# Block 1's attention: the low parts of the pool groups are moved forward in VectorE's order

## The chip, the cores and the metric

The kernel runs on one core of a Trainium2 chip. The metric is the device time of one execution in microseconds (us). Below, the median of several executions is given, and one more execution was profiled. The engines are TensorE (PE, with its weight loads listed as PEld), VectorE (DVE), ScalarE (ACT), GpSimd (POOL) and SyncE (SP), which issues the loads.

## The reference, cut to what matters

Two transformer blocks on 512 tokens of width 1024. The first block, cut to its parts:

```python
h = rms_norm(x, norm1_g)
proj = h @ w_in                      # q, k, v (512 columns each) and u (512 columns)
a = neighbourhood_attention(rms_norm(q), rms_norm(k), v, rpb)   # 8 heads of 64
# pool: four groups g of 128 channels, windows w = 2, 4, 8, 16
mean = (csum[hi] - csum[lo]) / (hi - lo)     # over w tokens around each
p = einsum(mean - u, w_pool) * pool_scale
x = x + concat(a, p) @ w_out                 # 8 chunks of 128 input channels: 4 of heads, 4 of pool
x = x + (silu(norm(x) @ w_gate) * (norm(x) @ w_up)) @ w_down
```

The second block has windowed attention, a short convolution, gates and another feed-forward part. The change doesn't touch it.

## The kernel before, in words

All tensors lie transposed, features on the partitions and the 512 tokens along a row. A float32 product is made of three passes: each operand is split into a high part (what the matmul's input format keeps) and a low part (the rest), and TensorE multiplies high by high, high by low and low by high. `step` (its matmuls are L1514) is one chunk of 128 input features for one or two blocks of 128 outputs. The high part of an activation is written by ScalarE into `g_hi`; VectorE then computes value minus high part into `g_lo`. The weights go the same way in panels of 256 columns: ScalarE writes `w_hi` (L667), GpSimd `w_lo` (L577).

Every engine has its own instruction stream, executed in the order in which it is written, and the streams meet in semaphores. For block 1's attention all streams walk through the same numbered slots `u`, two at a time (`for u in range(0, SPAN + 1, 2)`), with 16 units (a head and two blocks of 128 queries). In slot u TensorE does the scores of units u, u+1, the value product of units u-4, u-3, and the transposes of units u-2, u-1. Beside these stand matmul steps of the rest of the input projection (slots 0 to 12) and, from slot 13, of the output projection (`OUT1_AT`). Its panel OUT1 takes the chunks in the order 0 (heads), 4 (pool), 1, 5, 2, 6, and behind the loop 7 (pool group 3) and 3 (heads 3). Its first step waits for heads 0 and for the low parts of pool groups 0 and 1 (`pool_ready` 2). Behind the loop, step 7 waits for `pool_ready` 4 and step 3 for `heads_ready` 4, in that order.

A pool group g goes through this chain:

- VectorE takes the projection block out of PSUM (`take_in`, L981), adds shifted copies g+1 times (`pool_sums`, L1195) and subtracts (`pool_means`, L1209 to L1213).
- TensorE multiplies by `w_pool` (`pool_matmul`, L1755) at the end of slot 10, 11, 14 and 17 for groups 0 to 3 (`POOL_AT`).
- ScalarE writes the high part (L788, `pool_hi`) in the same slot, behind the exponentials and normalisations of the slot's two units and behind any weight split due there.
- VectorE computes the low part (L1250) and signals `pool_ready`.

In one pass of its loop VectorE does, for an even u: the masked scores of units u and u+1 (L1133, L1139), the splits of the turned pair u-2, u-1 (`split_turned`, L1151), every fourth slot the low part of a finished chunk of heads (L1272, L1274), the inverses of the exponentials' sums (L1123), and then `beside_dve1(u)` and `beside_dve1(u + 1)`, which hold the pool sums and means. Pool sums stand at slots 8, 9, 11 (group 2: take and first sum), 12 (group 2: second and third sum), 13 (group 3: take and first sum), 14 (group 3: second and third) and 15 (group 3: fourth); means at 9, 10, 13 and 16. The low part of group g stands at the end of slot `POOL_AT`+1: slots 11, 12, 15 and 18.

Of the kernel before, what the change touches and what calls it, by code (L numbers as in the profile page):

```python
# [29 lines left out]
ALU = mybir.AluOpType  # L30
# [9 lines left out]
def two_blocks(  # L40
# [31 lines left out]
    with ExitStack() as ctx:  # L72
        def sb(name, shape, dt=F32):
            return ctx.enter_context(nc.sbuf_tensor(name, shape, dt))

        def sem(name):
            return ctx.enter_context(nc.semaphore(name))

        ps = ctx.enter_context(nc.psum_tensor("ps", [P, 8, 512], F32))
# [3 lines left out]
        g_hi = sb("g_hi", [P, KC * T], F32R)  # L83
        g_lo = sb("g_lo", [P, KC * T], F32R)
# [62 lines left out]
        def col(name, i=0):  # L147
            return vec[:, bass.ds(vec_of[name] + i, 1)]
# [122 lines left out]
        pool_hi = sem("pool_hi")  # L271
        pool_ready = sem("pool_ready")
# [33 lines left out]
        def chunk(t, k):  # L306
            return t[:, bass.ds(k * T, T)]
# [7 lines left out]
        def low_of(t):  # L315
            return t.bitcast(F32)
# [76 lines left out]
        MEANS_AT, POOL_AT = {9: 0, 10: 1, 13: 2, 16: 3}, {10: 0, 11: 1, 14: 2, 17: 3}  # L393
# [22 lines left out]
        def unit1(u):  # L416
            return 2 * (u // 4) + u % 2, ((3, 0), (1, 2))[u // 2 % 2]
# [559 lines left out]
        def _(dve):  # L977
# [73 lines left out]
            def q_take(c):  # L1051
                n, m = qk_panel(c), qk_block(c)
                dve.wait_ge(mm_done, 2 * n + m + 1)
                b = bank(n or -1, m)
                dve.tensor_tensor(inner_q(qk_chunk(c)), inner(b), inner(rs[:, :]), ALU.mult)
                dve.tensor_tensor(border_q(qk_chunk(c)), border(b), border(rs[:, :]),
                                  ALU.mult).then_inc(evacuated, 1)

            def k_take(c):
                take_in(qk_panel(c), qk_block(c), qk_panel(c), qk_chunk(c))  # L1060
# [12 lines left out]
            def qk_invert(half):  # L1073
                dve.wait_ge(qk_rooted, half)
                dve.reciprocal(qk_root[:, :], qk_root[:, :]).then_inc(qk_inverted, 1)
# [5 lines left out]
            def qk_norm(c):  # L1081
                dve.wait_ge(qk_spread, c + 1)
                dve.scalar_tensor_tensor(qk_chunk(c), qk_chunk(c), col(QK[c][0]), qk_bank(c),
                                         ALU.mult, ALU.mult).then_inc(qk_ready, 1)

            def v_take(n, m):
                if n == 5:
                    dve.wait_ge(v_ready, m + 1)
                dve.wait_ge(mm_done, 2 * n + m + 1)
                dve.tensor_tensor(v_t[:, m, 0:T].rearrange("p (j w c) -> p j w c", j=4, c=16),  # L1090
                                  by_chunk(bank(n, m)), by_chunk(rs[:, :]), ALU.mult).then_inc(evacuated, 1)
# [10 lines left out]
            def v_turn(a, quarters=range(4)):  # L1102
                dve.wait_ge(evacuated, 2 * 2 + a + 1)
                ins = turn_blocks(v1[:, :, a * P:(a + 1) * P], v_t[:, a, 0:T], quarters)
                if 3 in quarters:
                    ins.then_inc(v_ready, 1)

            def v_copy(a):
                dve.wait_ge(v_turned, a - 1)
                dve.tensor_copy(v1[:, :, a * P:(a + 1) * P],  # L1110
                                v_bank(a).rearrange("p (j c) -> p j c", j=4)).then_inc(v_ready, 1)
# [32 lines left out]
            def split_turned(u, pt, masks, apart):  # L1144


                dve.wait_ge(probs_turned, u // 2 * 2 + 2)
                if u >= 2:
                    dve.wait_ge(pv_done, u - 1)
                turned = ps[:, 6, u % 2 * 256:u % 2 * 256 + 256]  # L1150
                dve.tensor_tensor(  # L1151
                    pt[:, u % 2, :].rearrange("p (s i c) -> p s i c", s=2, i=2),
                    bass.AP(turned.tensor, turned.offset, [list(turned.ap[0]), [0, 2], [P, 2], [1, P]]),
                    masks if apart else
                    bass.AP(masks.tensor, masks.offset, [list(masks.ap[0]), list(masks.ap[1]), [0, 2], list(masks.ap[3])]),
                    ALU.mult).then_inc(pt_ready, 1)
# [23 lines left out]
            def pool_sums(g, doublings):  # L1180

                m = g % 2
                body = u_pad[:, m, PAD:PAD + T]
                if 0 in doublings:
                    n = IN1 + 6 + g // 2
                    if g >= 2:
                        dve.wait_ge(pool_mm, g - 1)
                    take_in(n, m, n, body)
                    dve.wait_ge(evacuated, 2 * n + m + 1)
                for k in doublings:  # L1190
                    d = 1 << k
                    src, n_in = (win[:, (k - 1) % 2, :], U - d + 1) if k else (u_pad[:, m, :], U)
                    if k:
                        dve.wait_ge(win_step, steps_before(g) + k)
                    dve.tensor_tensor(win[:, k % 2, 0:n_in - d], src[:, 0:n_in - d], src[:, d:n_in],  # L1195
                                      ALU.add).then_inc(win_step, 1)
# [19 lines left out]
            def steps_before(g):  # L1216
                return sum(3 + i for i in range(g))

            def beside_dve1(u):
                if u == 1:  # L1220
                    v_turn(1)
                for a in V_COPY_AT.get(u, ()):
                    v_copy(a)
                if u == min(SUMS_AT):
                    dve.memset(u_pad[:, :, 0:PAD], 0.0)
                    dve.memset(u_pad[:, :, PAD + T:U], 0.0).then_inc(pads_cleared, 1)
                    dve.wait_ge(pads_cleared, 1)
                    dve.wait_ge(edge_ready, 1)
                if u == INVERT_AT:
                    qk_invert(1)  # L1230
                for c in NORM_AT.get(u, ()):
                    qk_norm(c)
                if u == Q_TAKE_AT:
                    for c in (4, 6):
                        q_take(c)
                if u == K_TAKE_AT:
                    for c in (5, 7):
                        k_take(c)
                if u == V_TAKE_AT:
                    dve.memset(sq_sum[:, :], 0.0).then_inc(sum_cleared, 1)  # L1240
                    for m in range(2):
                        v_take(5, m)
                if u in MEANS_AT:
                    pool_means(MEANS_AT[u])
                if u in SUMS_AT:
                    pool_sums(*SUMS_AT[u])
                if u - 1 in POOL_AT:
                    g = POOL_AT[u - 1]
                    dve.wait_ge(pool_hi, g + 1)
                    dve.scalar_tensor_tensor(chunk(g_lo, 4 + g), ps[:, g, :], col("pool", g),  # L1250
                                             low_of(chunk(g_hi, 4 + g)), ALU.mult, ALU.subtract)\
                       .then_inc(pool_ready, 1)

            dve.wait_ge(mask1_ready, 1)
            parts1 = mask1[:, 2:6, :].rearrange("p (s i) c -> p s i c", s=2)
            for u in range(0, SPAN + 1, 2):
                if u < UNITS:
                    for v in (u, u + 1):
                        h, bs = unit1(v)
                        dve.wait_ge(scores_done, v + 1)  # L1260
                        if v >= 4:
                            dve.wait_ge(probs_turned, v - 3)
                        merged_scores(v, bs, p1, [bias[:, h, int(b == 0), :] for b in bs], 1.0, -4 * MASKED)
                if u == ROOTS_AT + 1:
                    root_low(1)
                if 2 <= u < UNITS + 2:
                    for v in (u - 2, u - 1):
                        split_turned(v, pt1, parts1, 0 in unit1(v)[1])
                if u >= 6 and u % 4 == 2:
                    a = (u - 6) // 4  # L1270
                    dve.wait_ge(heads_hi, a + 1)
                    dve.tensor_tensor(inner(chunk(g_lo, a)), inner_q(ps[:, 7, :]),  # L1272
                                      inner(low_of(chunk(g_hi, a))), ALU.subtract)
                    dve.tensor_tensor(border(chunk(g_lo, a)), border_q(ps[:, 7, :]),  # L1274
                                      border(low_of(chunk(g_hi, a))), ALU.subtract).then_inc(heads_ready, 1)
                if u < UNITS:
                    inverse_sums(u)
                    inverse_sums(u + 1)
                beside_dve1(u)
                beside_dve1(u + 1)  # L1280

            dve.tensor_scalar(neg_sink[:, :], sink[:, :], -1.0, None, ALU.mult).then_inc(sink_ready, 1)
# [119 lines left out]
            for u in range(0, SPAN + AFTER, 2):  # L1402
                g = UNITS + u
# [544 lines left out]
```

## Time and profile before

| | us |
|---|---|
| median of 3 runs | 1197.21 (1196.47 to 1197.65) |
| profiled execution, own time | 1196.92 |
| its span in the trace | 1195.2 |
| TensorE busy | 1185.7, 99% of the span |
| VectorE busy | 624.5, 52% |
| ScalarE busy | 484.3, 41% |
| GpSimd busy | 551.3, 46% |

The granted TensorE clock is 1.0 of full speed over the whole span. Slots 10 to 18 of block 1's attention lie between about 107 and 139 us of the span. A row of a timeline gives start, duration (of the merged run, if several instructions are merged), engine, line, operation, what it writes and reads, and in brackets the engine's idle time before it with what ended it.

### The profile page before, as it was taken

How to read it: one execution, taken by the hardware profiler on the slowest of the kernel's cores; microseconds unless marked ns; L12 is line 12 of the kernel's file. 1: busy time of each engine (PE TensorE's matmuls, PEld its weight loads, DVE VectorE, ACT ScalarE, POOL GpSimd, SP SyncE). 2: the span in 40 equal slices, each digit the busy share in tenths (PEclk: the TensorE clock that was granted, in tenths of full speed). 3: DMA queues.
4: the chain of work that ended last, by engine and by line, in shares of the span. 5: the costliest groups of instructions: out<-in, count | busy, mean ns of one | idle time of the engine just before them, and what ended most of it. 6: DMA issues, size and time to landing. Idle time of an engine off the chain costs nothing.

```text
span 1195.2 us, 17009 instructions
## 1 busy us (share of the span) xinstructions
PE 1185.7 (99%) x5777; PEld 975.0 (82%) x5777; DVE 624.5 (52%) x936; ACT 484.3 (41%) x771; POOL 551.3 (46%) x308
## 2 busy tenths in 40 slices
PE   9999999999999999999999999999999999999998
PEld 7777688888888888888777888888888888888888
DVE  5758764331244214484676255565777146632566
ACT  5454444432233213245565433434654134322444
POOL 4932244444444444464433566644444544444433
PEclk9999999999999999999999999999999999999999
DMA  8531133333333333233321333443233333333221
GB/s 212 151 88 54 54 106 99 95 98 96 98 95 96 99 95 90 73 112 106 90 62 46 106 88 105 123 123 88 73 104 106 106 98 94 89 106 98 83 66 71
DMA packets 220116, 114.78 MB, mean 96 GB/s; under 512 B 4171, under 2 KB 218913, under 8 KB 220065
## 3 DMA queue, kind: packets, MB, share of 16 engines
q1 hardware_dynamic: 219905, 113.83, 33.0%
q8 instruction: 32, 0.52, 0.2%
q10 hardware_dynamic: 160, 0.27, 0.1%
q14 instruction: 19, 0.16, 0.0%
HBM read 111.99 MB, written 2.10 MB: 95 GB/s over the span
## 4 chain that ended last, share of the span: by engine, by line
PE 95%; DVE 2%; ACT 1%; issue 1%; DMA 1%; SPq 0%; POOL 0%; ACTq 0%; DVEq 0%
PE ps L1514 89%; PE ps L1898 3%; PE ps L1700 1%; PE ps L1666 1%; DMA mid<-in_x 1%; PE ps L1844 1%; PE ps L1685 0%; DVE mid L1151 0%; DVE sq_sum L988 0%; SPq L508 0%; DVE mid L1195 0%; PE ps L1755 0%; ACT h_hi L701 0%; PE ps L1586 0%; PE ps L1578 0%
## 5 line engine op out<-in xcount | busy, mean ns | idle before, releaser
L577 POOL TENSOR_TENSOR w_lo<-w_stage,w_hi 128x1024 fp32r<-128x1024 f32 x216 | 528.6, 2454 | 617.9 <-ACT w_hi L667 617.9
L1514 PE MATMUL ps<-h_hi,w_hi 128*128 128x512 f32 x1100 | 431.5, 392 | 0.2
L1514 PE MATMUL ps<-h_hi,w_lo 128*128 128x512 f32 x1100 | 428.2, 389 | 0.0
L1514 PE MATMUL ps<-h_lo,w_hi 128*128 128x512 f32 x1100 | 428.1, 389 | 0.0
L667 ACT ACTIVATE w_hi<-w_stage 128x1024 fp32r<-128x1024 f32 x216 | 226.9, 1058 | 433.2 <-PE ps L1514 423.5
L1514 PEld LDWEIGHTS ps<-h_hi,w_hi 128*128 128x128 f32 x1100 | 206.5, 188 | 47.2 <-issue 3.9
L1514 PEld LDWEIGHTS ps<-h_hi,w_lo 128*128 128x128 f32 x1100 | 206.5, 188 | 43.5
L1514 PEld LDWEIGHTS ps<-h_lo,w_hi 128*128 128x128 f32 x1100 | 206.6, 188 | 42.6 <-issue 0.5
L981 DVE TENSOR_TENSOR mid<-ps,rs 128x512 f32<-128x512 f32 x130 | 88.4, 687 | 222.1 <-PE ps L1514 221.8
L1514 PE MATMUL ps<-g_hi,w_hi 128*128 128x512 f32 x496 | 194.0, 391 | 1.6 <-issue 0.9
L1514 PE MATMUL ps<-g_lo,w_hi 128*128 128x512 f32 x496 | 193.0, 389 | 0.0
L1514 PE MATMUL ps<-g_hi,w_lo 128*128 128x512 f32 x496 | 193.0, 389 | 0.0
L1288 DVE TENSOR_TENSOR xT<-xT,ps 128x512 f32 x56 | 38.1, 686 | 155.4 <-PE ps L1514 155.3
L1324 DVE SCALAR_TENSOR_TENSOR mid<-mid,vec 128x512 f32<-128x512 f32 x88 | 101.0, 1205 | 25.6 <-ACT mid L838 25.6
L1514 PEld LDWEIGHTS ps<-g_hi,w_hi 128*128 128x128 f32 x496 | 93.1, 188 | 22.2 <-issue 1.7
L1514 PEld LDWEIGHTS ps<-g_hi,w_lo 128*128 128x128 f32 x496 | 93.1, 188 | 19.5
L1514 PEld LDWEIGHTS ps<-g_lo,w_hi 128*128 128x128 f32 x496 | 93.1, 188 | 19.4 <-issue 0.2
L1334 DVE TENSOR_TENSOR mid<-mid 128x512 f32<-128x512 f32 x44 | 62.4, 1417 | 27.8 <-ACT mid L844 25.1
L846 ACT ACTIVATE g_hi<-mid 128x512 f32 x44 | 27.8, 632 | 74.7 <-DVE mid L1334 74.7
L844 ACT ACTIVATE mid<-mid 128x512 f32<-128x512 f32 x44 | 27.5, 625 | 72.2 <-DVE mid L1324 72.2
L1336 DVE TENSOR_TENSOR g_lo<-mid,g_hi 128x512 f32 x44 | 31.6, 718 | 43.9 <-ACT g_hi L846 43.9
L988 DVE TENSOR_TENSOR sq_sum<-sq_sum,sq 128x512 f32<-128x512 f32 x24 | 40.6, 1691 | 0.0
(194 smaller groups left out, 802.1 us busy)
## 6 DMA issues: line engine op xcount, KB each, us to landing
w_stage<-in_w_up SPq DMA_DIRECT2D x66, 512.0 KB, 3.8
w_stage<-in_w_in SPq DMA_DIRECT2D x48, 512.0 KB, 3.9
w_stage<-in_w_down SPq DMA_DIRECT2D x32, 512.0 KB, 3.8
w_stage<-in_w_gate SPq DMA_DIRECT2D x22, 512.0 KB, 3.8
w_stage<-in_w_out SPq DMA_DIRECT2D x16, 512.0 KB, 3.8
w_stage<-in_w_down SPq DMA_DIRECT2D x16, 384.0 KB, 3.3
mid<-in_x SPq DMA_DIRECT2D x4, 512.0 KB, 5.9
w_stage<-in_w_attn_branch SPq DMA_DIRECT2D x8, 256.0 KB, 2.8
```

The costliest lines, as they stand in the source:

```text
L577: pool.tensor_tensor(w_lo[:, s, c], w_stage[:, s, c], low_of(w_hi[:, s, c]), ALU.subtract).then_inc(w_lo_ready, 1)
L667: act.activation(w_hi[:, s, c], w_stage[:, s, c], ACT.Copy).then_inc(w_hi_ready, 1)
L844: act.activation(gate, gate, ACT.Silu).then_inc(f_silu, 1)
L846: act.activation(chunk(g_hi, 2 * i + j), up, ACT.Copy).then_inc(f_hi, 1)
L981: dve.tensor_tensor(out, bank(par, m), rs[:, :], ALU.mult).then_inc(evacuated, 1)
L988: dve.tensor_tensor(sq_sum[:, :], sq_sum[:, :], squares, ALU.add).then_inc(sq_added, 1)
L1288: dve.tensor_tensor(chunk(xT, m), chunk(xT, m), bank(par, e), ALU.add).then_inc(evacuated, 1)
L1324: dve.scalar_tensor_tensor(o, f_in[:, 2 * e + j, 1 - tap:1 - tap + T], col(f"fconv{1 - tap}", c + FC * e), o, ALU.mult, ALU.add)\
L1334: dve.tensor_tensor(up, gate, up, ALU.mult).then_inc(f_prod, 1)
L1336: dve.tensor_tensor(chunk(g_lo, 2 * i + j), up, low_of(chunk(g_hi, 2 * i + j)), ALU.subtract).then_inc(f_ready, 1)
L1514: ins = pe.matmul(bank(par if banks is None else banks, m), a, b, start=first and i == 0, stop=last and i == 2)
L1898: ins = pe.matmul(o, a, b, start=j == 0 and k == 0 and i == 0, stop=stop and i == 2, skip_group_check=j == 3)
```

## The change

The low part of a pool group is taken out of `beside_dve1` into `pool_low(u)`, which VectorE now calls in two places: for an even slot u right behind the splits (so ahead of a head chunk's low part, the inverses and all of `beside_dve1(u)`), and for an odd slot u+1 between `beside_dve1(u)` and `beside_dve1(u + 1)`. The instruction, its wait and its signal are the same.

```diff
+            def pool_low(u):
+                if u - 1 in POOL_AT:
+                    g = POOL_AT[u - 1]
+                    dve.wait_ge(pool_hi, g + 1)
+                    dve.scalar_tensor_tensor(chunk(g_lo, 4 + g), ps[:, g, :], col("pool", g),
+                                             low_of(chunk(g_hi, 4 + g)), ALU.mult, ALU.subtract)\
+                       .then_inc(pool_ready, 1)
+
             def beside_dve1(u):
...
                 if u in SUMS_AT:
                     pool_sums(*SUMS_AT[u])
-                if u - 1 in POOL_AT:
-                    g = POOL_AT[u - 1]
-                    dve.wait_ge(pool_hi, g + 1)
-                    dve.scalar_tensor_tensor(chunk(g_lo, 4 + g), ps[:, g, :], col("pool", g),
-                                             low_of(chunk(g_hi, 4 + g)), ALU.mult, ALU.subtract)\
-                       .then_inc(pool_ready, 1)
...
                         split_turned(v, pt1, parts1, 0 in unit1(v)[1])
+                pool_low(u)
                 if u >= 6 and u % 4 == 2:
...
                 beside_dve1(u)
+                pool_low(u + 1)
                 beside_dve1(u + 1)
```

So group 0 (slot 11) moves ahead of the take and the first sum of group 2; group 1 (slot 12) ahead of the inverses of units 12 and 13 and two sums of group 2; group 2 (slot 15) ahead of the fourth sum of group 3; group 3 (slot 18) ahead of the low part of head chunk 3.

## Rows read from the trace of the kernel before

**Rows 1.** The page: busy time of each engine.
```profile
PE 1185.7 (99%) x5777; PEld 975.0 (82%) x5777; DVE 624.5 (52%) x936; ACT 484.3 (41%) x771; POOL 551.3 (46%) x308
```

**Rows 2.** Waits, 90 to 142 us: us in total, times, longest.
```profile
PEld ps L1514 <- DVE g_lo L1250: 1.1, 1, 1.1
PEld ps L1755 <- DVE mid L1213: 0.6, 1, 0.6
```

**Rows 3.** TensorE's timeline, the places where it stands or could.
```profile
123.06 0.47 PE L1514 MATMUL ps<-g_hi,w_hi 128*128 128x512 f32 x1 [0.92 <-issue]
...
135.26 1.12 PE L1755 MATMUL ps<-mid,w_pool_sb 128*128 128x512 f32 x2
...
138.59 0.40 PE L1514 MATMUL ps<-g_hi,w_lo 128*128 128x512 f32 x1
139.64 0.50 PE L1514 MATMUL ps<-g_hi,w_hi 128*128 128x512 f32 x1 [0.65 <-DVE g_lo L1250]
```

**Rows 4.** VectorE's timeline, slot 11 and the start of slot 12.
```profile
115.21 0.68 DVE L981 TENSOR_TENSOR mid<-ps,rs 128x512 f32<-128x512 f32 x1
...
117.23 0.75 DVE L1250 SCALAR_TENSOR_TENSOR g_lo<-ps,vec,g_hi 128x512 fp32r<-128x512 f32 x1 [0.60 <-ACT g_hi L788]
118.03 0.30 DVE L1133 COPY_PREDICATED ps<-mask,ps 128x128 f32<-128x128 int32 x1
```

**Rows 5.** ScalarE's timeline, slots 10 and 11: the high parts of groups 0, 1.
```profile
116.53 1.47 ACT L788 ACTIVATE g_hi<-ps,vec 128x512 fp32r<-128x512 f32 x2
```

**Rows 6.** GpSimd's timeline, 106 to 140 us: all that starts there.
```profile
116.70 2.38 POOL L577 TENSOR_TENSOR w_lo<-w_stage,w_hi 128x1024 fp32r<-128x1024 f32 x1 [8.96 <-ACT w_hi L667]
123.36 2.70 POOL L577 TENSOR_TENSOR w_lo<-w_stage,w_hi 128x1024 fp32r<-128x1024 f32 x1 [4.29 <-ACT w_hi L667]
```

**Rows 7.** VectorE's timeline, slots 12 and 13 and the start of 14.
```profile
120.74 0.22 DVE L1123 RECIPROCAL inv_sum<-exp_sum 128x2 f32<-128x2 f32 x2
120.87 1.43 DVE L1195 TENSOR_TENSOR mid<-mid 128x525 f32<-128x525 f32 x2
122.21 0.74 DVE L1250 SCALAR_TENSOR_TENSOR g_lo<-ps,vec,g_hi 128x512 fp32r<-128x512 f32 x1
122.87 0.17 DVE L1209 TENSOR_TENSOR edge<-mid,inv_edge 128x16 f32<-128x16 f32 x1
...
123.75 0.68 DVE L981 TENSOR_TENSOR mid<-ps,rs 128x512 f32<-128x512 f32 x1
124.47 2.16 DVE L1195 TENSOR_TENSOR mid<-mid 128x527 f32<-128x527 f32 x1
126.55 0.41 DVE L1133 COPY_PREDICATED ps<-mask,ps 128x256 f32<-128x256 int32 x1
```

**Rows 8.** ScalarE's timeline, slot 12.
```profile
120.93 1.28 ACT L770 ACTIVATE mid<-mid,inv_sum 128x128 f32<-128x128 f32 x4 [0.36 <-DVE inv_sum L1123]
122.23 1.06 ACT L667 ACTIVATE w_hi<-w_stage 128x1024 fp32r<-128x1024 f32 x1
```

**Rows 9.** VectorE's timeline, slots 14 to 18.
```profile
130.31 2.16 DVE L1195 TENSOR_TENSOR mid<-mid 128x525 f32<-128x525 f32 x3
132.39 0.74 DVE L1250 SCALAR_TENSOR_TENSOR g_lo<-ps,vec,g_hi 128x512 fp32r<-128x512 f32 x1
133.05 1.28 DVE L1151 TENSOR_TENSOR mid<-ps,mask 128x512 f32<-128x512 f32 x2
134.24 0.16 DVE L1209 TENSOR_TENSOR edge<-mid,inv_edge 128x16 f32<-128x16 f32 x1
...
138.17 0.56 DVE L1272 TENSOR_TENSOR g_lo<-ps,g_hi 128x384 fp32r<-128x384 f32 x1 [2.97 <-ACT g_hi L800]
...
138.84 0.74 DVE L1250 SCALAR_TENSOR_TENSOR g_lo<-ps,vec,g_hi 128x512 fp32r<-128x512 f32 x1
```

**Rows 10.** ScalarE's timeline, slots 14 to 17.
```profile
131.55 0.67 ACT L788 ACTIVATE g_hi<-ps,vec 128x512 fp32r<-128x512 f32 x1
...
136.42 0.69 ACT L788 ACTIVATE g_hi<-ps,vec 128x512 fp32r<-128x512 f32 x1 [4.20 <-PE ps L1755]
```

## The prediction, written before the changed kernel was run

> **What bounds the kernel now.** I read the page first: TensorE is busy 99% of the span [rows 1], so a change to VectorE's order can only act where TensorE stands still for VectorE, or by making it do so. The waits inside block 1's attention come next. They show TensorE's weight loads held for the low part of a pool group (1.1 us) and for a pool group's mean (0.6 us) [rows 2]. TensorE's own timeline puts these at three places [rows 3]: at 123.06, where the output projection's first step waits for pool group 1's low part, at 135.26, where group 3's pool product waits for its mean, and at 139.64, where step 7 waits for group 3's low part. Last I read the timelines of VectorE, ScalarE and GpSimd side by side. The reader is to see there that from 118.03 until the mean of group 3 at 135.2 VectorE does not stand still once: each row begins where the one before ends [rows 4, 7, 9]. In this stretch it is VectorE that sets the pace, and TensorE has the slack. Whatever makes VectorE wait there comes out at 135.26.
>
> **Part 1: group 0, slot 11, a loss.** The low part waits for ScalarE's `pool_hi`. ScalarE's order is not touched: it does the two high parts, behind a weight split, from 116.53 on, 1.47 us for both, so the first is done at about 117.2 [rows 5]. Before, VectorE filled the time with group 2's take from 115.21 and its first sum, stood 0.60 us and began the low part at 117.23 [rows 4]. Now the low part is asked for at 115.21. VectorE stands 117.23 - 115.21 = 2.0 us instead of 0.6, does the low part (0.66 from start to the next start, as 122.21 to 122.87 [rows 7]) until 117.89, and only then take (0.72, as 123.75 to 124.47 [rows 7]) and sum. Queued behind the waiting instruction are that take, that sum and the masked scores of units 12 and 13.
>
> The sum would start at 118.61. GpSimd is in a weight split from 116.70 to 119.08 then [rows 6]. In the trace, the sum that started at 124.47 inside GpSimd's 123.36 to 126.06 took 2.16 us [rows 6, 7] where three such sums together take 2.16 [rows 9]; VectorE's next instruction began 0.49 us after GpSimd's end. So a sum that meets GpSimd is done about 0.49 us past its end. Here that gives 119.57. Without the hold it would be 118.61 + 0.67 = 119.28. Scores of slot 12 thus begin at 119.57 instead of 118.03 [rows 4]: 1.54 us later, bounds 1.25 (no hold) and 1.95 (the sum runs in full behind GpSimd, and the next begins 0.9 past it). I take 1.54, from the nearest row.
>
> **Part 2: group 1, slot 12.** The low part goes from 122.21 to right behind the splits, which end at 120.74 [rows 7]: by itself 1.47 us earlier. Its `pool_hi` is long there. But everything is 1.54 late, so it starts at 122.28, and TensorE resumes at about 123.1, as before. The 0.92 us gap [rows 3] stays, its gain eaten by part 1. The inverses behind it come 0.66 us later than their order had them: ends at 123.07. ScalarE normalises 0.19 us after the first inverse began [rows 7, 8], from 123.13, and splits the weights 1.3 us on [rows 8], from 124.43; GpSimd follows 1.13 us behind (122.23 to 123.36 [rows 6, 8]), from 125.56 to 127.94 at 2.38 us.
>
> VectorE meanwhile does two sums (1.34), the mean (122.87 to 123.75, 0.88) and the take (0.72) [rows 7], and would start group 3's first sum at 126.01. GpSimd started 0.45 us before it, so the sum is held to its end again, and VectorE's next begins at 127.94 + 0.49 = 128.43, where it was 126.55 [rows 7]. That is 1.88 later: 1.54 from part 1 and 0.34 more hold, because GpSimd's start moves by the inverse's delay as well.
>
> What the row shows is a hold to GpSimd's end. The Trainium skill ("SBUF — State Buffer", section "Who interferes with whom") says why the order matters: a VectorE instruction with two SBUF inputs and a GpSimd one that reads SBUF exclude each other, and whichever issues first runs in full. By that rule, had the sum started ahead of GpSimd, VectorE would pay nothing here. The trace has only the case in which GpSimd was first for this sum.
>
> **Part 3: group 2, slot 15, a loss.** All of slot 14 is shifted by 1.88: inverses, normalisations and `pool_hi` 3, done at 131.55 + 0.67 = 132.22 before [rows 10] and 134.10 now. VectorE's two sums from 130.31 + 1.88 end at 133.57 (0.69 each [rows 9]). Before, a third sum filled the time and the low part began at 132.39 without a wait; now VectorE waits until 134.13, 0.56 us. Low part (0.66), fourth sum (0.69), splits (1.19) follow, and the mean begins at 136.67 instead of 134.24 [rows 9]. That is 2.43 us. TensorE's pool product starts 1.02 us after that start [rows 3, 9], at 137.69 instead of 135.26. TensorE's own way there, over the turns that wait for the normalisations, moves by the 1.88 alone, and it had stood 0.6 us there before [rows 2], so the mean decides.
>
> **Part 4: group 3, slot 18, a gain.** Everything of slot 18 starts from the pool product. Before, VectorE's low part of heads stood at 138.17, waiting for ScalarE, and pool's low part behind it at 138.84; step 7 began at 139.64 where the step ahead of it would have let it begin at 138.59 + 0.23 = 138.82 [rows 3, 9]. Now pool's low part starts behind its high part (136.42 + 0.69 [rows 10]) at 137.15 in the old time, is done at 137.9, and step 7 follows at 138.82. Step 3, 1.4 us behind, needs the heads' low part, done about 138.9: no wait. Gain 139.64 - 138.82 = 0.82 us, bounds 0.65 (the gap shown) and 1.05 (start to start).
>
> **The sum.** 1.54 + 0.34 + 0.56 - 0.82 = 1.62 us on the path. No instruction is added, no DMA and no weight split changes its queue, and with TensorE busy 99% of the span [rows 1] there is hardly a gap further on that could take the delay back. The profiled execution goes from 1196.92 to 1198.54. The median of the runs shown is 0.29 higher than it, so the forecast for the median is 1197.21 + 1.6 = 1198.8.
>
> **Rivals.**
> A. The second hold turns round: the sum at 126.01 starts ahead of GpSimd's split. Against it stands a margin of 0.45 us between two chains that both start at the inverses; for it, that margin is small beside the trace's scatter. VectorE then goes on at 126.01 + 0.67 = 126.68 instead of 128.43; the shift behind slot 13 is 0.13. Then 0.13 + 0.56 - 0.82 = -0.13: 1197.1. The Trainium skill's rule named above is what would make this so.
> B. Not slower: `pool_hi` of groups 0 and 2 is there when asked. The places are 115.21 and 133.57; the point from which it decides is a high part done within 0.6 us of the question, so that VectorE never falls behind its old times. Then the gaps at 123.06 and 139.64 go, 0.92 + 0.82 = 1.7 us: 1195.5. For it: both gaps are really in the trace [rows 3]. Against it: ScalarE's rows put the first high part 2.0 us past the question [rows 4, 5], and nothing ahead of it changes.
> C. Dearer: the held sums cost their full length behind GpSimd (0.4 more in part 1, of which GpSimd's next start takes as much again), and the end gives nothing back because step 3 then waits for the heads' low part. 1.62 + 0.4 + 0.82 = 2.8: 1200.0.
> D. VectorE's loss is absorbed, TensorE's slack being larger than I read: then only the end changes, -0.8 to 0, some 1196.8. Against it: the wait for the mean at 135.26 [rows 2].
>
> **How the numbers follow.** Forecast 0.62 (own range 1198.0 to 1199.7), A 0.12, B 0.05, C 0.14, D 0.07. The range 1196.7 to 1200.3 leaves out B, part of D and the far end of C. A measurement of this kernel can tell about 0.2% (2.4 us) from no change. Faster than 1194.8 is the far end of B: 0.03. Slower than 1199.6: most of C and the upper end of the forecast: 0.19. The rest, 0.78, is within 0.2%, and there mostly on the slow side.
>
> **What would show it.** Right: an idle of about 2.0 us before the first L1250 with ScalarE's L788 as its releaser, and one of 0.5 to 0.6 before the third; sums (L1195) at about 118.6 and 126 stretched beyond their 0.7; TensorE's gap near 123 still there; the pool product of group 3 near 137.7; no gap between steps 6 and 7 behind it, and step 7 near 141.3. Wrong: the first L1250 starting before 117; TensorE resuming at 122.1; the second stretched sum at 0.7; a new wait for the heads' low part at step 3.

## The result, and the profile after

| | before | changed |
|---|---|---|
| median, us | 1196.96 (20 runs) | 1198.38 (20 runs) |
| lowest to highest | 1196.47 to 1198.23 | 1197.70 to 1199.48 |
| profiled execution, own time | 1196.92 | 1198.67 |
| its span | 1195.2 | 1196.9 |

The ratio of the times is 1.0013, 95% interval 1.0007 to 1.0019. The kernel became slower by 1.4 to 1.6 us, clear of noise but within 0.2%. The forecast was 1.6.

The page of the changed kernel, part 1, is as before but for TensorE's busy time, 1.4 us more ([rows 1]):

```profile
PE 1187.1 (99%) x5777; PEld 976.9 (82%) x5777; DVE 625.0 (52%) x936; ACT 484.1 (40%) x771; POOL 550.6 (46%) x308
```

No instruction was added, so longer busy time on TensorE is a first hint that something about its speed changed. The waits from 90 to 144 us add VectorE's side: its low parts now wait for ScalarE 5.1 us in three places, where it was 0.6 in one [rows 4]. TensorE's value products (L1704) and turns (L1670) have waits that the kernel before did not have.

```profile
DVE g_lo L1223 <- ACT g_hi L788: 5.1, 3, 2.6
...
PE ps L1704 <- DVE g_lo L1277: 1.3, 1, 1.3
...
PE ps L1670 <- ACT mid L770: 0.4, 1, 0.4
```

Of the 5.1 us, 2.6 is at slot 18, where VectorE has nothing else that is ready. VectorE's timeline of the changed kernel, slots 10 to 18, answers to [rows 4, 7, 9]. The low part is now L1223. The mean of group 1 (L1213), ahead of all that was moved, starts at 114.47 here and started at 114.62 before, so 0.15 us is added to every difference of a start:

```profile
114.47 0.67 DVE L1213 SCALAR_TENSOR_TENSOR mid<-mid 128x496 f32<-128x496 f32 x1
117.08 0.75 DVE L1223 SCALAR_TENSOR_TENSOR g_lo<-ps,vec,g_hi 128x512 fp32r<-128x512 f32 x1 [1.94 <-ACT g_hi L788]
...
118.46 1.01 DVE L1195 TENSOR_TENSOR mid<-mid 128x527 f32<-128x527 f32 x1
119.40 0.28 DVE L1133 COPY_PREDICATED ps<-mask,ps 128x128 f32<-128x128 int32 x1
...
122.10 0.74 DVE L1223 SCALAR_TENSOR_TENSOR g_lo<-ps,vec,g_hi 128x512 fp32r<-128x512 f32 x1
...
125.95 2.23 DVE L1195 TENSOR_TENSOR mid<-mid 128x527 f32<-128x527 f32 x1
128.11 0.42 DVE L1133 COPY_PREDICATED ps<-mask,ps 128x256 f32<-128x256 int32 x1
...
131.54 0.28 DVE L1277 TENSOR_TENSOR g_lo<-ps,g_hi 128x128 fp32r<-128x128 f32 x1
...
133.81 0.75 DVE L1223 SCALAR_TENSOR_TENSOR g_lo<-ps,vec,g_hi 128x512 fp32r<-128x512 f32 x1 [0.51 <-ACT g_hi L788]
...
136.28 0.17 DVE L1209 TENSOR_TENSOR edge<-mid,inv_edge 128x16 f32<-128x16 f32 x1
136.57 0.67 DVE L1213 SCALAR_TENSOR_TENSOR mid<-mid 128x496 f32<-128x496 f32 x1
139.88 0.75 DVE L1223 SCALAR_TENSOR_TENSOR g_lo<-ps,vec,g_hi 128x512 fp32r<-128x512 f32 x1 [2.64 <-ACT g_hi L788]
140.91 0.56 DVE L1275 TENSOR_TENSOR g_lo<-ps,g_hi 128x384 fp32r<-128x384 f32 x1 [0.28 <-ACT g_hi L800]
```

The reader is to see the idle of 1.94 us, the two sums of 1.01 and 2.23 us where 0.7 is normal, and the idle of 0.51. GpSimd's timeline, for [rows 6], shows its two instructions beside those sums:

```profile
116.55 2.36 POOL L577 TENSOR_TENSOR w_lo<-w_stage,w_hi 128x1024 fp32r<-128x1024 f32 x1 [8.97 <-ACT w_hi L667]
125.25 2.37 POOL L577 TENSOR_TENSOR w_lo<-w_stage,w_hi 128x1024 fp32r<-128x1024 f32 x1 [6.34 <-ACT w_hi L667]
```

TensorE's timeline, for [rows 3] (L1518 the steps, L1704 the value products, L1670 the turns, L1759 the pool product):

```profile
122.94 0.47 PE L1518 MATMUL ps<-g_hi,w_hi 128*128 128x512 f32 x1 [0.98 <-issue]
...
131.97 0.89 PE L1704 MATMUL ps<-mid 128*64 128x128 f32 x16 [1.32 <-DVE g_lo L1277]
133.26 0.80 PE L1670 MATMUL ps<-ident,mid 128*128 128x128 f32 x4 [0.40 <-ACT mid L770]
133.71 0.78 PE L1518 MATMUL ps<-g_hi,w_hi 128*128 128x512 f32 x1
134.28 0.63 PE L1518 MATMUL ps<-g_lo,w_hi 128*128 128x512 f32 x1
134.71 0.63 PE L1518 MATMUL ps<-g_hi,w_lo 128*128 128x512 f32 x1
...
138.10 1.02 PE L1759 MATMUL ps<-mid,w_pool_sb 128*128 128x512 f32 x2
...
141.57 0.40 PE L1518 MATMUL ps<-g_hi,w_hi 128*128 128x512 f32 x1
```

The gap near 123 is still there, and the one ahead of step 7 (141.57) is gone. New is the stretch from 133.26: steps of 0.63 us, 0.43 apart, where the others take 0.39 and stand 0.23 apart. The view by stretches says why. After the length of a stretch come the busy times of TensorE, its weight loads, VectorE, ScalarE and GpSimd; the last three columns are TensorE's granted clock, the DMA share and GB/s. First the changed kernel, then the one before:

```profile
131.00:133.00 2.00, 0.89 (x16) 0.78 (x16) 1.97 (x7) 1.36 (x6) 0.00 (x0) 1.00 0.03 8
133.00:137.00 4.00, 3.74 (x12) 3.07 (x13) 3.45 (x8) 0.78 (x2) 0.00 (x0) 0.58 0.00 0
```

```profile
133.00:137.00 4.00, 3.85 (x24) 2.39 (x24) 2.17 (x6) 0.58 (x1) 0.00 (x0) 1.00 0.00 0
```

A clock of 0.58 over four microseconds is a mix of the two levels, 1.2 GHz for most of it (0.50 over 134 to 137 us) and 2.4 GHz for the rest. TensorE had stood 1.32 and 0.40 us just before. In this profile it therefore reaches the pool product at 138.10, 0.86 us after the end of VectorE's mean (136.57 + 0.67 = 137.24). In the kernel before it was 0.06 us.

### The profile page after: what moved, and what is told of

Read it like the earlier page. It is cut to its first block, busy times and chain, and to the rows that moved or that the text cites. A ratio compares the mean times of both kernels' runs of the same rounds, so it can differ in the third digit from the quotient of the medians.

```text
span 1196.9 us, 17009 instructions
## 1 busy us (share of the span) xinstructions
PE 1187.1 (99%) x5777; PEld 976.9 (82%) x5777; DVE 625.0 (52%) x936; ACT 484.1 (40%) x771; POOL 550.6 (46%) x308
## 4 chain that ended last, share of the span: by engine, by line
PE 96%; DVE 2%; issue 1%; ACT 1%; POOL 0%; ACTq 0%; DVEq 0%; POOLq 0%
PE ps L1518 89%; PE ps L1902 3%; PE ps L1704 1%; PE ps L1670 1%; PE ps L1848 1%; DVE mid L1151 0%; PE ps L1570 0%; PE ps L1548 0%; PE ps L1689 0%; DVE sq_sum L988 0%; DVE mid L1195 0%; DVE mid L981 0%; DVE ps L1133 0%; ACT mid L770 0%; ACT w_hi L667 0%
## 5 line engine op out<-in xcount | busy, mean ns | idle before, releaser
L1518 PE MATMUL ps<-h_hi,w_hi 128*128 128x512 f32 x1100 | 431.6, 392 | 0.1
L1518 PE MATMUL ps<-h_hi,w_lo 128*128 128x512 f32 x1100 | 428.2, 389 | 0.0
L1518 PE MATMUL ps<-h_lo,w_hi 128*128 128x512 f32 x1100 | 428.1, 389 | 0.0
L1518 PEld LDWEIGHTS ps<-h_hi,w_hi 128*128 128x128 f32 x1100 | 206.5, 188 | 47.2 <-issue 3.9
L1518 PEld LDWEIGHTS ps<-h_hi,w_lo 128*128 128x128 f32 x1100 | 206.5, 188 | 43.2
L1518 PEld LDWEIGHTS ps<-h_lo,w_hi 128*128 128x128 f32 x1100 | 206.6, 188 | 42.6 <-issue 0.5
L1518 PE MATMUL ps<-g_hi,w_hi 128*128 128x512 f32 x496 | 194.6, 392 | 1.0 <-issue 1.0
L1518 PE MATMUL ps<-g_lo,w_hi 128*128 128x512 f32 x496 | 193.6, 390 | 0.0
L1518 PE MATMUL ps<-g_hi,w_lo 128*128 128x512 f32 x496 | 193.5, 390 | 0.0
L1518 PEld LDWEIGHTS ps<-g_hi,w_hi 128*128 128x128 f32 x496 | 93.5, 189 | 21.3 <-issue 1.8
L1518 PEld LDWEIGHTS ps<-g_lo,w_hi 128*128 128x128 f32 x496 | 93.6, 189 | 19.6 <-issue 0.2
L1518 PEld LDWEIGHTS ps<-g_hi,w_lo 128*128 128x128 f32 x496 | 93.5, 189 | 19.5
```

Of the source, the lines that this page charges most:

```text
L1518: ins = pe.matmul(bank(par if banks is None else banks, m), a, b, start=first and i == 0, stop=last and i == 2)
```

## The experiments

All times are medians, with the kernel before run beside each on the same chip (1196.82 to 1196.93). The intervals of single ratios are about 0.0009 wide to each side, 1.1 us, so differences below 1 us between two kernels rest on their traces, compared from the start of group 1's mean (L1213) onward as above. A trace is one execution of the 11 of its kernel.

**Each low part alone.** Four kernels, each with one group's low part early and the other three where they were:

```diff
+            EARLY = (0,)      # (1,), (2,), (3,)
-            def pool_low(u):
-                if u - 1 in POOL_AT:
+            def pool_low(u, early=True):
+                if u - 1 in POOL_AT and (POOL_AT[u - 1] in EARLY) == early:
...
                 if u in SUMS_AT:
                     pool_sums(*SUMS_AT[u])
+                pool_low(u, False)
```

> Only group 0's low part (slot 11) stands early; the other three stand where they stood before. My account (VectorE's order sets the pace, the wait at slot 11 costs 1.2 us and the sums meet GpSimd's weight split): 1.9 us of idle before the first low part, masked scores of slot 12 about 1.5 us later, the second sum still held, TensorE's gap near 123 us grown to about 2.4 us, and +1.3 to +1.5 us against the kernel before. Rival 'no loss from the wait, the loss is the clock': TensorE's clock falls behind that gap and the kernel loses less than 0.5 us where it doesn't fall.

Measured: 1199.21 against 1196.93, +2.3 us, ratio 1.0019 (1.0009 to 1.0028). The direction is as expected, the size is 0.8 to 1.0 too small in my account. VectorE's and TensorE's timelines of this kernel, and the stretch with the granted clock:

```profile
115.06 0.67 DVE L1213 SCALAR_TENSOR_TENSOR mid<-mid 128x496 f32<-128x496 f32 x1
117.67 0.75 DVE L1225 SCALAR_TENSOR_TENSOR g_lo<-ps,vec,g_hi 128x512 fp32r<-128x512 f32 x1 [1.94 <-ACT g_hi L788]
...
126.44 2.15 DVE L1195 TENSOR_TENSOR mid<-mid 128x527 f32<-128x527 f32 x1
128.91 0.43 DVE L1133 COPY_PREDICATED ps<-mask,ps 128x256 f32<-128x256 int32 x1 [0.32 <-PE ps L1692]
```

```profile
125.02 0.76 PE L1521 MATMUL ps<-g_hi,w_hi 128*128 128x512 f32 x1 [2.45 <-issue]
...
138.12 1.02 PE L1762 MATMUL ps<-mid,w_pool_sb 128*128 128x512 f32 x2
```

```profile
124.00:131.00 7.00, 5.98 (x46) 4.33 (x46) 6.54 (x18) 2.20 (x7) 2.83 (x1) 0.76 0.24 68
```

The idle of 1.94 and the gap of 2.45 us are as forecast. What I left out is the way back: TensorE, late by its gap and then at a low clock, is late with the scores of slot 14, and VectorE has to wait for them (0.32 us). The pool product comes (138.12 - 115.06) - (135.26 - 114.62) = 2.42 us later than before: the mean ahead of it is 2.08 late, and TensorE gets there 0.40 us after the mean's end instead of 0.06. The clock alone doesn't make the loss: the two of its 11 executions with the mean clock at 1.000 still took 1198.3, 1.4 us over the kernel before. The six at 0.998 took 1199.3 and the three at 0.999 took 1199.2. Two executions are few, so how the loss divides is a reading, not a measurement.

> Only group 1's low part (slot 12) stands early. My account: TensorE's gap near 123 us goes (0.9 us earlier there), but that is TensorE's slack only; the inverses come 0.66 us later, with them GpSimd's split, and the sum that meets it is held some 0.3 us longer, so the pool product of group 3 comes 0.3 us later: +0.3 us, bounds 0 and +0.5. Rival 'the gap is the path': -0.9 us.

Measured: 1197.01, +0.1 us (ratio 1.0002, 0.9993 to 1.0011). The profiled execution is the slowest of the 11, at 1201.17 us. Its start of group 1's mean is 4.12 us late: at 36.92 us TensorE had stood 1.93 us for GpSimd's `w_lo`, and the granted clock was 0.62 over 38 to 42 us. Its trace is used only from that mean onward. TensorE reaches the output projection's first step without a gap, and nothing comes of it. Its timeline shows where the time is given back, a wait of 1.04 us for the low part of heads and 0.40 for the normalisations:

```profile
118.74 0.67 DVE L1213 SCALAR_TENSOR_TENSOR mid<-mid 128x496 f32<-128x496 f32 x1
```

```profile
134.71 0.89 PE L1707 MATMUL ps<-mid 128*64 128x128 f32 x16 [1.04 <-DVE g_lo L1280]
136.00 0.66 PE L1673 MATMUL ps<-ident,mid 128*128 128x128 f32 x4 [0.40 <-ACT mid L770]
...
139.56 1.12 PE L1762 MATMUL ps<-mid,w_pool_sb 128*128 128x512 f32 x2 [0.15 <-DVE mid L1213]
```

The pool product still waits for VectorE's mean, and starts (139.56 - 118.74) - 20.64 = 0.18 us later than before. So the rival of -0.9 us, which lies at the edge of the ratio's interval, is refuted by these rows.

> Only group 2's low part (slot 15) stands early. My account: VectorE idles 0.5 to 0.6 us before it, the mean of group 3 comes that much later: +0.5 us. Rival 'the idle is absorbed in front of the pool product': 0.

Measured: 1196.98, +0.05 us (ratio 0.9999, 0.9990 to 1.0008), where +0.5 was expected; the interval holds both and decides nothing. In the trace (an execution of 1197.41 us) the idle is there, the pool product starts at 135.73 where it was 135.26, and step 7 0.48 us later. Both kernels' means of group 1 start within 0.01 us of each other.

```profile
132.24 0.75 DVE L1225 SCALAR_TENSOR_TENSOR g_lo<-ps,vec,g_hi 128x512 fp32r<-128x512 f32 x1 [0.52 <-ACT g_hi L788]
```

```profile
135.73 1.12 PE L1762 MATMUL ps<-mid,w_pool_sb 128*128 128x512 f32 x2 [0.63 <-DVE mid L1213]
...
140.12 0.49 PE L1521 MATMUL ps<-g_hi,w_hi 128*128 128x512 f32 x1 [0.65 <-DVE g_lo L1225]
```

> Only group 3's low part (slot 18) stands early. My account: the gap ahead of step 7 goes, -0.8 us. Rival 'step 3 then waits for the heads' low part': 0 to -0.1.

Measured: 1195.83, -1.1 us, ratio 0.9993 (0.9984 to 1.0002). The gap ahead of step 7 is gone, and its row in the list of waits with it. From the pool product to step 7 it is 3.57 us where it was 4.38, a gain of 0.81; the median's -1.1 is within its interval of that. The four alone add up to +2.3 + 0.1 + 0.05 - 1.1 = +1.3, close to the +1.4 to +1.6 of the change, though they don't simply add: inside the change, group 1's early low part keeps TensorE's gap at 0.98 us where group 0 alone made it 2.45.

**Without the long GpSimd instruction.** The changed kernel, with most of panel 9's low part left out, and GpSimd's loop over panels 6 to 9 written out for it:

```diff
-            def low_part(n, s):
+            def low_part(n, s, width=HALF):
...
+            for n in range(6, 10):
+                low_part(n, n % 2, 8 if n == 9 else HALF)
-            with pool.Fori(3, PANELS // 2) as i:
+            with pool.Fori(5, PANELS // 2) as i:
```

> The changed kernel, but GpSimd writes only 8 of 1024 columns of each block's low part of panel 9 (the rest of that low part is left out), so no long GpSimd instruction lies beside VectorE's sums in slots 11 to 13. My account (two sums are held to the end of GpSimd's instruction, 0.3 us and 1.5 us): both sums take 0.7 us, the scores of slot 14 come 1.7 us earlier than in the changed kernel, no gap of 1.3 us near 131 us, and -1.7 to -1.9 us against the changed kernel, which is -0.2 to -0.4 against the kernel before. Rival 'the long sums are something else': as the changed kernel, +1.4 us.

Measured: 1196.25, -0.6 us against the kernel before by the medians (ratio 0.9999, 0.9990 to 1.0008, so not told from no change) and -2.1 against the changed kernel run beside it (1198.39). VectorE's two sums (now L1197) and TensorE's pool product:

```profile
118.12 0.71 DVE L1197 TENSOR_TENSOR mid<-mid 128x527 f32<-128x527 f32 x1
...
125.31 0.71 DVE L1197 TENSOR_TENSOR mid<-mid 128x527 f32<-128x527 f32 x1
```

```profile
135.12 1.12 PE L1761 MATMUL ps<-mid,w_pool_sb 128*128 128x512 f32 x2 [0.62 <-DVE mid L1215]
```

Both sums are back at 0.71 us. That the long sums were GpSimd's doing is shown. The price of -2.1 is not theirs alone: the stand of 1.32 us is 0.31 here, and the granted clock stays at 1.00 over 133 to 137 us.

**TensorE kept busy.** The changed kernel, with five small matmuls in the gap:

```diff
+                if u == 16:
+                    pe.wait_ge(scores_read, u)
+                    busy(FILL)       # FILL = 5
                 if u >= 4:
                     pe.wait_ge(v_ready, 2 if u - 4 < UNITS // 2 else 4)
```

> The changed kernel with five 128x128 matmuls by ones (into a free bank) on TensorE ahead of slot 16's value product, where it stands 1.3 us. Theory 'the half clock behind that standing is part of the loss': the granted clock stays at 1.0 from 133 to 137 us, the pool product of group 3 starts at the mean's end near 137.3 instead of 138.1, and the kernel is 0.7 us faster than the changed one: +0.7 us against the kernel before. Rival 'the clock's fall costs nothing, VectorE's mean decides anyway' or 'the fall doesn't hang on this gap': as the changed kernel, +1.4 us.

Measured: 1198.23, +1.4 us against the kernel before, ratio 1.0012 (1.0003 to 1.0021). The trace bears out the theory: the clock stays at 1.00, and the product starts at the mean's end. Its own mean of group 1 began at 114.07, so 136.90 is 137.30 in the changed kernel's time: 0.8 us earlier than 138.10, by the one edit.

```profile
133.00:137.00 4.00, 3.37 (x17) 2.53 (x16) 3.40 (x7) 0.38 (x1) 0.00 (x0) 1.00 0.00 0
```

```profile
136.90 1.13 PE L1760 MATMUL ps<-mid,w_pool_sb 128*128 128x512 f32 x2 [0.63 <-DVE mid L1214]
```

The median hardly follows: 1198.23 against 1198.39, 0.2 us where 0.7 was expected, and with 11 executions of each the two can't be told apart. It may be that not every execution is like the profiled one. A fall like it takes (1 - 0.58) x 4 = 1.7 us off a span of 1197, 0.0014 of the mean clock. Of the 31 executions of the changed kernel 11 show 0.998, at medians of 1198.7 and 1198.8, where those at 0.999 have 1198.3 in both sets; none of the filled kernel's 11 shows 0.998. The four at 1.000 can't have had such a fall, and took 1197.8, 1198.3, 1198.7 and 1199.5, with a middle no lower than that of the others. The mean clock is also a blurred sign: it holds the end of the span, where the granted clock is below 1 in the kernel before too (0.84 over the last 2.2 us, 0.78 over the last 3.9 us of the changed one), and the one execution at 0.998 of group 1 alone had its fall at 38 us. So the half clock costs 0.8 us at the pool product in the profiled execution (0.7 at step 7, which comes 141.57 - 114.47 = 27.10 us after group 1's mean in the changed kernel and 140.47 - 114.07 = 26.40 in the filled one); that it comes in about a third of the executions is an estimate from the mean clocks, not shown.

**The changed kernel again.**

> The changed kernel once more, for TensorE's clock. If the half clock from 133 to 137 us hangs on the kernel's gaps, it is there again; if it was chance, it is gone, and the pool product starts near 137.5. Time +1.4 us against the kernel before.

Measured: 1198.39, +1.6 us, ratio 1.0014 (1.0005 to 1.0023). The stretch with the fall is there once more, as expected if it hangs on the kernel's gaps. By the mean clocks it is not in every execution, but both profiled ones are at 0.998, so no profile shows the changed kernel without it. The stretch:

```profile
133.00:137.00 4.00, 3.60 (x13) 2.89 (x13) 3.45 (x8) 0.96 (x3) 0.00 (x0) 0.60 0.00 0
```

**A version that is faster than both.** If VectorE's held sum is the pace, the sum has to start ahead of GpSimd. ScalarE's split of panel 9's second block, which triggers GpSimd's, is put off until the mean ahead of the sum is done:

```diff
                 for n, m, k in BESIDE1[u]:
                     if k == KC - 2:
+                        if u == 12:
+                            act.wait_ge(pool_in, 3)
                         ahead(n, n % 2, [m])
```

Run with groups 1 and 3 early, with none early, and with group 3 early:

> Groups 1 and 3 early, groups 0 and 2 where they were, and ScalarE's split of panel 9's second block (and with it GpSimd's) put off until group 2's mean is done, so that group 3's first sum starts ahead of GpSimd. My account: that sum takes 0.7 us, TensorE's gaps near 123 and ahead of step 7 are both gone, and the pool product of group 3 comes 1.2 us earlier: -2.0 us against the kernel before, bounds -1.2 and -2.4. Rival 'whoever is second is held and VectorE pays all the same': -0.8 us at most, from group 3 alone.

> The kernel before with nothing moved but ScalarE's split of panel 9's second block, put off until group 2's mean is done. My account: the held sum falls to 0.7 us and group 3's mean comes 1.4 us earlier, but TensorE still stands 0.9 us near 123 and so reaches the pool product only 0.3 us earlier than before; the gap ahead of step 7 stays. -0.3 us. Rival 'VectorE alone is the pace': -1.3 us.

> As the run before, and group 3's low part early. My account: -0.3 - 0.8 = -1.1 us. The 0.9 us between this and the version with group 1 early as well (-2.0) is what group 1's move is worth once VectorE no longer sets the pace, where alone it was worth nothing.

| | median, us | against before | ratio, interval |
|---|---|---|---|
| late split, groups 1 and 3 | 1194.79 | -2.0 | 0.9984, 0.9975 to 0.9993 |
| late split alone | 1196.43 | -0.5 | 0.9994, 0.9985 to 1.0004 |
| late split, group 3 | 1195.24 | -1.7 | 0.9986, 0.9977 to 0.9995 |

By the traces, step 7 comes 2.12, 0.64 and 1.43 us earlier than before, counted from group 1's mean; the expectations were 2.0, 0.3 and 1.1. The sum and GpSimd's instruction in the first of these, from VectorE's and GpSimd's timelines:

```profile
125.42 0.71 DVE L1197 TENSOR_TENSOR mid<-mid 128x527 f32<-128x527 f32 x1
```

```profile
125.95 2.44 POOL L577 TENSOR_TENSOR w_lo<-w_stage,w_hi 128x1024 fp32r<-128x1024 f32 x1 [6.06 <-ACT w_hi L667]
```

The two overlap by 0.18 us, and now the sum takes 0.71 us and GpSimd's instruction is a little long (2.44, and 2.41 in the other two kernels, where 2.36 is free). That is what the Trainium skill says ("SBUF — State Buffer", section "Who interferes with whom"): the one that issues first has the shared pair of ports for its whole instruction. The rows agree in the direction; with so short an overlap they don't measure GpSimd's own wait. The rival, that VectorE pays all the same, falls. The pool product of group 3 starts at 134.75 with the mean of group 1 at 115.44, which is 1.33 us earlier than before. In the late split alone (group 1's mean at 114.97) the mean of group 3 was expected 1.4 us earlier and is 0.87: VectorE, ahead now, waits 0.35 us for TensorE's scores of slot 14. The product is TensorE's own to start, and is 0.54 earlier:

```profile
123.40 0.47 PE L1523 MATMUL ps<-g_hi,w_hi 128*128 128x512 f32 x1 [0.92 <-issue]
...
135.07 1.02 PE L1764 MATMUL ps<-mid,w_pool_sb 128*128 128x512 f32 x2
```

So the gap near 123, worth nothing while VectorE was the pace, is worth 0.8 us at the pool product by the traces (1.33 - 0.54) once it isn't. By the medians it is 1195.24 - 1194.79 = 0.45, within the intervals of both, where 0.9 was expected.

## Why the prediction was right, point by point

- **VectorE is the pace in slots 12 to 17.** Shown by the traces. Group 1 alone took away TensorE's gap and gained nothing; a delay on VectorE (group 2 alone, idle 0.52 us) came out at the pool product as 0.47 us. TensorE's slack was smaller than I read: the 0.6 us of [rows 2] is its weight load's wait, and its matmuls ended at 134.72 + 0.39 = 135.11, 0.15 us ahead of the product at 135.26. In two of the experiments (group 0 alone, the late split alone) VectorE had to wait for TensorE.

```profile
134.72 0.39 PE L1514 MATMUL ps<-g_hi,w_lo 128*128 128x512 f32 x1
```

- **Part 1, 1.54 us.** The wait was 1.94 us (2.0 forecast), the sum 1.01 us, the scores of slot 12 late by 119.40 - 118.03 + 0.15 = 1.52.
- **Part 2, 0.34 more hold.** 128.11 - 126.55 + 0.15 = 1.71, so 0.19 more. The split followed the normalisation by 1.19 us (124.13 - 122.94), where I took the 1.30 of [rows 8]. TensorE's gap stayed, as said (0.98).
- **Part 3, 0.56 us.** The idle was 0.51 us; the mean came 136.28 - 134.24 + 0.15 = 2.19 late, forecast 2.43, for the two small misses above.
- **The mean decides when the pool product starts.** Not in the profiled execution. I had said that TensorE's own way moves by 1.88 alone. It overlooked two things: the value product of slot 16 also waits for the low part of head chunk 2 (`heads_ready`), done at 131.54 + 0.28, so TensorE stood 1.32 us, longer than for the splits alone, and behind that standing the clock fell. The run with the gap filled shows the price where it falls: there the mean does decide, 0.8 us earlier. How often it falls is open.
- **Part 4, a gain of 0.82 us.** Shown by group 3 alone (0.81 in its trace, gap gone; -1.1 by the median) and by the changed kernel's steps, which run through.
- **The sum.** With the sizes measured: 1.52 + 0.19 + 0.48 - 0.81 = 1.38 us where the clock holds, which is what the filled kernel's trace has at step 7, and 2.08 in the profiled execution of the changed kernel, where it falls. Medians: +1.4 and +1.6. If the fall came in a third of the executions, the mean would be 1.6; that is an estimate. The forecast of 1.6 for the difference was partly luck: its terms were 0.24 us too large, and the clock, which only adds, was left out. The forecast of 1198.8 for the median was 0.4 too high, 0.25 of it because the three runs shown had a median of 1197.21 where 20 have 1196.96.
- **The rivals.** A, the sum ahead of GpSimd, didn't happen in the change (GpSimd was 0.70 us ahead, 125.25 against 125.95), and its mechanism is true: the late split brings it about. B fell with the idle of 1.94 us; its price was wrong too, since the gap near 123 alone was worth nothing. In C neither the full hold nor a wait at step 3 came. D fell with the result, and with the trace of group 2 alone.

What stays open is in which executions of the changed kernel the clock falls, and why; two were profiled, and for the others only the mean clock is known. How much of the +1.4 to +1.6 us of the medians is the clock is open with it.

## What to carry to other kernels

An instruction that waits on an in-order engine must not be put ahead of work that is ready, when that engine is the pace: read the releaser's own time first, and price the move by the idle it opens, not by how early its result would be. Before asking what a gap on the busiest engine is worth, ask who sets the pace up to the next meeting point; the same gap was worth 0 and 0.8 us here. Where VectorE's two-input sums meet a long GpSimd instruction, who starts first decided here who pays (2.23 us or 0.71 for the sum), and a wait on the engine that triggers GpSimd is enough to turn it round.

## What the runs showed of the hardware that was not expected

TensorE's granted clock fell to 0.58 over 133 to 137 us after it had stood 1.32 and 0.40 us, to 0.76 over 124 to 131 us after 2.45 us (group 0 alone), and to 0.62 over 38 to 42 us after 1.93 us (group 1 alone). In the kernel before TensorE stood 0.92 us near 123, and in the one with group 1 alone 1.04 and 0.40 us ahead of 136.00; the clock stayed at 1.00 behind both. The executions differ: 11 of 31 of the changed kernel, 6 of 11 of the one with group 0 alone and 1 of 11 of the one with group 1 alone have a mean clock of 0.998, none of the 87 of the kernel before that were run beside the experiments. The mean clock doesn't say where in the span a fall lies.

VectorE's next instruction began 0.49 us after the end of GpSimd's in each of the three held sums (126.55 against 126.06 before; 119.40 against 118.91 and 128.11 against 127.62 in the changed kernel).
